# A chunked RWKV-7 recurrence: Y as blocks on a 128x128 diagonal, one product per pair of heads for X and T, another order of the work

## The chip, the core and the metric

The kernel is one program on one core of a Trainium2 chip. A core has five engines that run their own instruction streams and meet only at semaphores: TensorE (PE, the matrix array), VectorE (DVE), ScalarE (ACT), GpSimd (POOL) and SyncE (SP, which here only issues DMAs). TensorE writes its results to PSUM, eight banks of 128 partitions by 512 fp32 numbers; DVE and ACT copy them from there to SBUF. The metric is the device time of one execution in microseconds. Before the change it was 2288.89 us, the median of three (2284.65 to 2291.32).

## The reference, cut to what matters

The program is a decoder trunk of two layers for 512 tokens of 1024 channels. The change touches only the time mixing of the first layer, a recurrence over 16 heads of 64 channels:

```python
def step(S, inp):
    r_t, d_t, k_t, v_t, kk_t, akk_t = inp
    s_kk = jnp.einsum('bhvk,bhk->bhv', S, kk_t)
    S = S * d_t[:, :, None, :] - s_kk[..., None] * akk_t[:, :, None, :] + v_t[..., None] * k_t[:, :, None, :]
    return S, jnp.einsum('bhvk,bhk->bhv', S, r_t)

S0 = jnp.zeros((B, N_HEADS, HEAD_DIM, HEAD_DIM), F32)
_, o = lax.scan(step, S0, (tm(r_h), tm(decay), tm(k_h), tm(v_h), tm(kk), tm(kk * a_h)))
```

Everything else (memory cross-attention, the block-sparse attention of the second layer, 32 experts in each layer, the norms) is computed as before by both kernels.

## The kernel before

The 512 tokens are cut into 8 chunks (`CH`) of 64 (`L`), and the state S is carried from chunk to chunk. Inside a chunk the recurrence is a triangular system. Its matrix X is strictly triangular, so the inverse I + X + X^2 + ... is built from squarings: T starts as I + X, and five times X becomes X times X and T becomes T + X T. The kernel holds X and its transpose Y, since the array multiplies by the transpose of the operand that it holds as weights.

The 16 heads stand as 8 pairs: one head of a pair in partitions 0 to 63, the other in 64 to 127. Four pairs make a group `g`, and there are two groups, so that one can be copied while the other is multiplied. Group g has the PSUM banks 4g to 4g+3: the Gram products and the state (4g), X (4g+1), Y and the product with T (4g+2), and the right side, the solution and the output (4g+3).

All PE work of this stage before the change is in 64x64 quarters of the array. `both_ways` (L2187 and L2189) issues two products for each head, one `across` that writes the other half of the partitions and one `own` that writes the same half, so that all four quarters have work. `each_head` (L2174) issues only own ones, so two quarters work. Each product in fp32 shows as two records of the trace, a transpose through the array's transpose mode (elsewhere in the program, L2001, L2420, L2519) as one.

For chunk c PE does, in this order and for both groups: `square(0)`, the right side of chunk c-1, `square(1)` and `times(1)`, the solution of chunk c-1 (`solved`), `square(2)` and `times(2)`, output and state of chunk c-1 (`out_and_state`, L2277 and L2280), `square(3)`, `times(3)` and `ahead_b` (Gram products of the next chunk L2207, and transposes of beta and kappa by products with the identity L2212), `square(4)`, `times(4)`, `ahead_k` (the transpose of X and more Gram products), and `times(5)`. After the last chunk a ninth round only finishes chunk 7.

ACT copies X, the transposes, right side, solution and output out of PSUM, in its own fixed order; where the copy crosses to the other half of the partitions it takes two instructions of 64 partitions (`crossed`, L944). DVE copies Y (L1534), adds to T (L1538), masks the Gram products (L1519 to L1528), adds to and decays the state (L1543, L1545) and prepares the next chunk (L1504 to L1511). The order on each engine is written out by hand, and `chunk_steps` counts the same order, so that each wait knows which value of a semaphore it needs. POOL does work on the gates beside the stage. The normalisation of the memory tokens on ACT and DVE (`mem_std` from L918, `mem_scaled` from L1493) stands at the end of the round of chunk 6.

SP issues the load of the memory tokens and of two halves of `mx_wkv` when the last chunk has been prepared, and everything after that behind later marks of PE's progress. When the stage has ended, PE goes on with transposes of the memory tokens (L2331).

## Time and profile before

| | |
|---|---|
| Median of three, and their range | 2288.89 us (2284.65 to 2291.32) |
| The profiled execution's own time | 2291.26 us |
| Its span in the trace | 2289.5 us |
| PE busy | 1942.3 us, 85% of the span |
| DVE, ACT, POOL busy | 851.1, 455.1, 192.7 us |
| Chain that ended last, by engine | PE 63%, DMA 20%, DVE 7%, SP's queue 4%, issue 3% |
| PE L2174 (`each_head`) | 2304 records, 86.4 us busy, mean 221 ns |
| DMA in slices 5 to 8 of 40 (the recurrence) | 1, 12, 5 and 45 GB/s |

Times are microseconds from the start of the span unless marked ns. The recurrence runs from about 234 to 448.5. The duration of a PE record reaches from its start to a modelled end, and records overlap, so how fast products follow one another is read from start times. "Issue" is time in which an engine waited for nothing that the profile shows. The clock column of a window is the granted TensorE clock as a share of 2.4 GHz.

### The profile page before, as it was taken

What the parts mean: (1) busy time and instruction counts of PE and PEld (TensorE: products, weight loads), DVE (VectorE), ACT (ScalarE), POOL (GpSimd) and SP (SyncE); (2) the same over time, 40 slices, a digit from 0 to 9 for tenths busy, and PEclk for the clock granted to TensorE, in tenths of its full rate; (3) what the DMA queues carried; (4) which work ended last, traced back from release to release, by engine and by line L of the source; (5) the groups of instructions that cost most, each with busy time, mean ns of one, the idle gap of its engine ahead of it and who ended that gap; (6) DMA issues with size and microseconds to landing.
All of it is one profiled execution on the core that took longest, in us unless ns stands there. A gap on an engine that the chain in (4) does not pass through costs nothing.

```text
span 2289.5 us, 34156 instructions
## 1 busy us (share of the span) xinstructions
PE 1942.3 (85%) x14412; PEld 1046.5 (46%) x14412; DVE 851.1 (37%) x1608; ACT 455.1 (20%) x1103; POOL 192.7 (8%) x234
## 2 busy tenths in 40 slices
PE   6999777799997888878786999999998888777773
PEld 6843777665845233222232445546855222222221
DVE  6655665483465111000003475761465111000003
ACT  1042665511112010000002004610112110000001
POOL 1000222020000111111110000000000111111110
PEclk9999999999998999899997999999998999999987
DMA  4310001304246999999995222023245999999995
GB/s 149 105 43 1 12 5 45 106 22 147 74 187 238 380 406 401 402 405 411 403 411 212 74 74 74 1 92 141 83 184 207 391 405 401 409 404 404 403 410 206
DMA packets 115942, 510.96 MB, mean 223 GB/s; under 512 B 21552, under 2 KB 22712, under 8 KB 99424
## 3 DMA queue, kind: packets, MB, share of 16 engines
q1 hardware_dynamic: 104688, 492.15, 55.4%
q0 software_dynamic: 10880, 16.81, 2.2%
q8 instruction: 102, 1.67, 0.3%
q14 instruction: 32, 0.26, 0.0%
q10 hardware_dynamic: 240, 0.07, 0.0%
HBM read 503.73 MB, written 24.12 MB: 231 GB/s over the span
## 4 chain that ended last, share of the span: by engine, by line
PE 63%; DMA 20%; DVE 7%; SPq 4%; issue 3%; ACT 2%; ACTq 0%; POOLq 0%; DVEq 0%
DMA big<-in_moe_w 19%; PE ps L2049 13%; PE ps L2584 12%; PE ps L2045 9%; PE ps L2613 4%; SPq L523 4%; PE ps L2174 3%; PE ps L2028 2%; PE ps L2126 2%; PE ps L2385 1%; PE ps L2483 1%; PE ps L2495 1%; PE ps L2346 1%; PE ps L2015 1%; PE ps L2391 1%
## 5 line engine op out<-in xcount | busy, mean ns | idle before, releaser
L2584 PE MATMUL ps<-big 128*64 128x512 f32 x2048 | 479.6, 623 | 63.3 <-DMA big<-in_moe_w 61.7
L2584 PEld LDWEIGHTS ps<-big 128*64 128x64 f32 x2048 | 161.2, 143 | 332.2 <-issue 321.0
L2049 PE MATMUL ps<-big 128*128 128x512 f32 x672 | 289.7, 592 | 0.0
L2613 PE MATMUL ps<-big 128*64 128x512 f32 x1024 | 256.3, 645 | 31.9 <-ACT big L1164 31.9
L1903 DVE SCALAR_TENSOR_TENSOR big<-big,ps 128x256 f32<-128x256 f32 x64 | 26.9, 421 | 523.5 <-ACT big L1157 523.5
L2045 PE MATMUL ps<-big 128*128 128x256 f32 x896 | 195.6, 381 | 6.3 <-DVE big L1387 6.3
L2049 PEld LDWEIGHTS ps<-big 128*128 128x128 f32 x672 | 127.4, 190 | 159.0 <-issue 158.7
L2045 PEld LDWEIGHTS ps<-big 128*128 128x128 f32 x896 | 171.2, 191 | 30.0 <-issue 6.5
L1894 DVE TENSOR_TENSOR big<-ps,gain_ffn 128x512 f32<-128x512 f32 x66 | 45.6, 691 | 357.8 <-PE ps L2619 357.8
L2613 PEld LDWEIGHTS ps<-big 128*64 128x64 f32 x1024 | 76.8, 146 | 170.1 <-issue 136.9
L1157 ACT ACTIVATE big<-ps 128x256 f32<-128x256 f32 x64 | 24.5, 383 | 570.6 <-PE ps L2584 570.6
L759 POOL DMA_INDIRECT scratch<-h_rows,big x34 | 33.0, 971 | 1160.8 <-DVE big L1879 776.6
L944 ACT ACTIVATE big<-ps 64x256 f32<-64x256 f32 x256 | 96.7, 378 | 79.5 <-PE ps L2189 35.5
L2595 PE MATMUL ps<-ident,big 128*128 128x128 f32 x128 | 28.0, 300 | 87.6 <-DVE big L1906 87.6
L2174 PE MATMUL ps<-big 64*64 64x64 f32 x2304 | 86.4, 221 | 10.7 <-issue 10.2
L1168 ACT ACTIVATE big<-ps 128x512 f32<-128x512 f32 x64 | 38.2, 597 | 272.5 <-PE ps L2613 258.6
L2174 PEld LDWEIGHTS ps<-big 64*64 64x64 f32 x2304 | 79.3, 137 | 12.8 <-issue 11.8
L1272 DVE TENSOR_TENSOR big<-ps,big 128x512 f32<-128x512 f32 x112 | 70.7, 683 | 38.2 <-PE ps L2049 38.2
L2595 PEld LDWEIGHTS ps<-ident,big 128*128 128x128 f32 x128 | 12.8, 140 | 142.5 <-DVE big L1906 142.5
L766 POOL DMA_INDIRECT y_rows<-big x64 | 63.9, 998 | 71.0 <-ACT big L1168 53.0
L759 POOL DMA_INDIRECT big<-h_rows,big x34 | 32.7, 962 | 408.9 <-ACT big L1168 369.4
L2189 PE MATMUL ps<-big 64*64 64x64 f32 (+1 forms) x1280 | 61.6, 232 | 2.8 <-issue 2.8
(347 smaller groups left out, 2369.9 us busy)
## 6 DMA issues: line engine op xcount, KB each, us to landing
big<-in_moe_w SPq DMA_DIRECT2D x182, 2048.0 KB, 33.2
big<-in_rw_wrkv SPq DMA_DIRECT2D x12, 1024.0 KB, 5.2
big<-in_mx_wkv SPq DMA_DIRECT2D x12, 1024.0 KB, 5.0
big<-in_moe_w SPq DMA_DIRECT2D x12, 1024.0 KB, 27.2
big<-in_mb_wqkv SPq DMA_DIRECT2D x12, 1024.0 KB, 6.5
big<-in_mx_wq SPq DMA_DIRECT2D x8, 1024.0 KB, 6.3
big<-in_mx_wo SPq DMA_DIRECT2D x8, 1024.0 KB, 5.1
big<-in_moe_w SPq DMA_DIRECT2D x16, 512.0 KB
```

The lines of the kernel that those rows point to most:

```text
L523: sp.dma_start(w13[b][:, s], src.rearrange("o p k n -> (o p) k n")).then_inc(e_w[l][3 * b + s], 16)
L759: pool.indirect_dma_start(hg[b], None, h_rows[l], bass.IndirectOffsetOnAxis(ap=idx_rows[0:BR, n_block:n_block + 1], axis=0), bounds_check= ...
L766: pool.indirect_dma_start(y_rows[l], bass.IndirectOffsetOnAxis(ap=idx_y[:, n_block:n_block + 1], axis=0), y[b], None, bounds_check=4 * T - ...
L944: ins = A(dst[to], src[at], ACT.Copy, scale=scale)
L1272: ins = V.tensor_tensor(x[:, t, cols], bank(s + (m, i))[:], x[:, t, cols], ALU.add)
L2028: ins = mm(d[:], lhsT=lhs[:, k, t * P:(t + 1) * P], rhs=w[:, k, :], start=k == 0, stop=k == KT - 1)
L2045: ins = mm(d[:, j * 256:(j + 1) * 256], lhsT=quarter(w)[:, k, at], rhs=acts[:, k], start=k == 0, stop=k == 3)
L2049: ins = mm(d[:], lhsT=acts[:, k, i * P:(i + 1) * P], rhs=quarter(w)[:, k], start=k == 0, stop=k == 3)
L2174: ins = mm(dst[r, q * width:(q + 1) * width], lhsT=lhs[r, q], rhs=rhs(r, q), start=i == 0, stop=i == len(terms) - 1)
L2189: o = mm(dst_o[r, q * width_o:(q + 1) * width_o], lhsT=lhs_o[r, q], rhs=rhs_o(r, q), start=True, stop=True)
L2584: ins = mm(ps[2 + b][half * BR:(half + 1) * BR, :], lhsT=hgT[b][:, k], rhs=w13[set_][:, :, k, half * 256:(half + 1) * 256], start=k == 0, ...
L2613: ins = mm(ps[5 + b][half * BR:(half + 1) * BR, :], lhsT=hT[b][:, c0:c0 + BR], rhs=w2[set_][:, f, half * HB:(half + 1) * HB], start=f == 0 ...
```

## The change

Y is now held as 128x128 matrices, one per pair, with the two heads' 64x64 matrices on the diagonal and zeros elsewhere (`Yb`, two copies, cleared once). X and T of a chunk lie beside each other (`XT`). One full-array product per pair with Y as weights (`paired`) then makes the next X and Y's product with T for both heads at once: 128 columns wide for levels 1 to 3, 64 columns where only X (level 0) or only T (levels 4 and 5) is wanted. The next Y is made by `power`, two 64x64 products per pair. Transposes are done on whole pairs in transpose mode: X for the first Y (`y0`), and beta with kappa (`beta_kappa`), 4 instructions each instead of 8 and 16 products. ACT now copies Y and its powers, DVE copies X. The right side shares its buffer with the solution (`ru`). The work of chunk c-1 is interleaved with the `power` products: those of c-1 use the quarters that `power` leaves free. The decay of the state moves behind the product for T of level 4 on DVE, and `mem_std` and `mem_scaled` move from the end of round 6 to the end of round 7.

```diff
-        pe += of(c, "xy1") + behind("rhs") + of(c, "xy2", "t2") + behind("u") + of(c, "xy3", "t3") + behind("s", "o")
-        pe += of(c, "xy4", "t4") + ahead("gram_b", "turned") + of(c, "y5", "t5") + ahead("y0", "gram_k") + of(c, "t6")
+        pe += of(c, "y1") + behind("rhs") + of(c, "x1", "y2") + behind("u") + of(c, "xt2", "y3") + behind("s", "o")
+        pe += of(c, "xt3", "y4") + ahead("gram_b") + of(c, "xt4", "y5", "t5") + ahead("y0", "gram_k", "turned") + of(c, "t6")
...
+            def blocks_out(y, src, across):
+
+                for h in range(2):
+                    to = slice(h * L, (h + 1) * L)
+                    at = slice((1 - h) * L, (2 - h) * L) if across else to
+                    ins = A(y[to, :, h, :], src[at], ACT.Copy)
+                return ins
+
+            def power_out(g, c, i):
+                wait_pe(act, g, c, f"y{i}")
+                blocks_out(y_of(g, i), half_bank(g, 1), i != 3).then_inc(act_done[g], 1)
...
+            def turned_out(g, c):
+                wait_pe(act, g, c, "turned")
+                for i, (name, scale) in enumerate((("bt", -1.0), ("kt", 1.0))):
+                    for h in range(2):
+                        ins = A(groups[g][name][c % 2][h * L:(h + 1) * L], by_head(g, 3, i)[:, :, h, :], ACT.Copy, scale=scale)
+                    ins.then_inc(act_done[g], 1)
...
-                if c == CH - 2:
+                if c == CH - 1:
                     mem_std()
...
+            def x_out(g, c, i):
+                wait_pe(dve, g, c, f"xt{i}" if i > 1 else "x1")
+                V.tensor_copy(groups[g]["XT"][c % 2][:, :, 0, :], both_of(g)[:, :, 0, :]).then_inc(dve_done[g], 1)
...
+            def power(g, c, i, q, across=True):
+
+                X, Y = groups[g]["XT"][c % 2], y_of(g, i - 1)
+                for h, (r, other) in enumerate(half_rows):
+                    ins = mm(ps[4 * g + 1][other if across else r, q * L:(q + 1) * L], lhsT=X[r, q, 0], rhs=Y[r, q, h], start=True,
+                             stop=True)
+                return ins
...
+            def paired(g, c, i, what):
+
+                Y, XT, dst = y_of(g, i), groups[g]["XT"][c % 2], ps[4 * g + 2]
                 for q in range(GP):
+                    if what == "xt":
+                        out_, rhs = dst[:, q * P:(q + 1) * P], XT[:, q].rearrange("p s t -> p (s t)")
+                    else:
+                        s_ = what == "t"
+                        out_, rhs = dst[:, q * P + s_ * L:q * P + (s_ + 1) * L], XT[:, q, int(s_)]
+                    ins = mm(out_, lhsT=Y[:, q].rearrange("p s t -> p (s t)"), rhs=rhs, start=True, stop=True)
+                ins.then_inc(pe_done[g], 1)
...
+            def y0(g, c):
+                for q in range(GP):
+                    ins = nc.tensor.transpose(ps[4 * g + 1][0:L, q * P:(q + 1) * P], groups[g]["XT"][c % 2][:, q, 0, :], ident[:])
+                ins.then_inc(pe_done[g], 1)
...
+            def second_level(g, c):
+
                 b = groups[g]
+                if c < CH:
+                    wait_act(pe, g, c, "y1")
+                    wait_dve(pe, g, c, "x1")
                 if c:
+                    wait_act(pe, g, c - 1, "rhs")
+                    wait_dve(pe, g, c - 1, "t6")
                 for q in range(GP):
+                    if c < CH:
+                        y = power(g, c, 2, q)
+                    if c:
+                        ins = per_pair(g, b["XT"][(c - 1) % 2][:, :, 1, :], b["ru"], ps[4 * g + 3], q)
+                if c < CH:
+                    y.then_inc(pe_done[g], 1)
+                if c:
+                    ins.then_inc(pe_done[g], 1)
+                if c < CH:
+                    paired(g, c, 1, "xt")
...
+            def fourth_level(g, c):
+
+                wait_act(pe, g, c, "y3")
+                wait_dve(pe, g, c, "t3")
+                if c + 1 < CH:
+                    wait_dve(pe, g, c + 1, "beta")
+                for q in range(GP):
+                    if c + 1 < CH:
+                        ins = gram(g, c + 1, "beta", q)
+                    if q < 2:
+                        power(g, c, 4, 2 * q)
+                        y = power(g, c, 4, 2 * q + 1)
...
+            def fifth_level(g, c):
+
+                wait_act(pe, g, c, "y4")
+                wait_dve(pe, g, c + 1, "bn") if c + 1 < CH else wait_dve(pe, g, c, "t4")
+                for q in range(GP):
+                    if c + 1 < CH and q < 2:
+                        gram(g, c + 1, "kappa", q)
+                    y = power(g, c, 5, q)
+                y.then_inc(pe_done[g], 1)
+                paired(g, c, 4, "t")
+
+            def next_first(g, c):
+                wait_act(pe, g, c - 1, "y5")
+                y0(g, c)
+                for q in range(2, GP):
+                    ins = gram(g, c, "kappa", q)
+                ins.then_inc(pe_done[g], 1)
+                beta_kappa(g, c)
```

The first level does the right side of c-1 (`per_pair` with N and v, and with kk and S) and `power(1)`, then `paired` for X. The third does output and state of c-1 and `power(3)`, then `paired`. All of a level is issued for group 0, then for group 1.

On PE, level 2 of a chunk with the solution of the chunk before it stands, in the kernel before, in these rows (L2187 and L2189 alternate head by head, L2174 is `each_head`; this is the end of one group's square, its product with T, and the two groups' solutions):

```order
L2187 MATMUL ps<-big 64x64
L2189 MATMUL ps<-big 64x64
L2187 MATMUL ps<-big 64x64
L2189 MATMUL ps<-big 64x64
L2174 MATMUL ps<-big 64x64 x8
L2174 MATMUL ps<-big 64x64 [waits dve_done0,act_done0]
L2174 MATMUL ps<-big 64x64 x7
L2174 MATMUL ps<-big 64x64 [waits dve_done1,act_done1]
L2174 MATMUL ps<-big 64x64 x7
```

All of it is in quarters of the array. Now the same level of group 0 and the start of group 1's are (L2204 is `power`, L2211 `per_pair`, L2223 `paired`):

```order
L2204 MATMUL ps<-big 64x64 [waits act_done0,dve_done0]
L2204 MATMUL ps<-big 64x64
L2211 MATMUL ps<-big 64x64 x2
L2204 MATMUL ps<-big 64x64 x2
L2211 MATMUL ps<-big 64x64 x2
L2204 MATMUL ps<-big 64x64 x2
L2211 MATMUL ps<-big 64x64 x2
L2204 MATMUL ps<-big 64x64 x2
L2211 MATMUL ps<-big 64x64 x2
L2223 MATMUL ps<-big 128x128 x4
L2204 MATMUL ps<-big 64x64 [waits act_done1,dve_done1]
```

The solution went into the level itself, the product with T and the one for X became four full-array products, and quarter and full-array products now alternate group by group. At the end of a round, before level 1 of the next chunk, PE's rows now are (L2236 is `y0`, L2230 `gram`, L2241 `beta_kappa`):

```order
L2236 MATMUL ps<-ident,big 64x128 [waits act_done0]
L2236 MATMUL ps<-ident,big 64x128 x3
L2230 MATMUL ps<-big 64x128 x4
L2241 MATMUL ps<-ident,big 128x128 x4
L2236 MATMUL ps<-ident,big 64x128 [waits act_done1]
L2236 MATMUL ps<-ident,big 64x128 x3
L2230 MATMUL ps<-big 64x128 x4
L2241 MATMUL ps<-ident,big 128x128 x4
L2223 MATMUL ps<-big 128x64 [waits dve_done0,act_done0]
L2223 MATMUL ps<-big 128x64 x3
L2223 MATMUL ps<-big 128x64 [waits dve_done1,act_done1]
L2223 MATMUL ps<-big 128x64 x3
```

The transposes of beta and kappa moved here from `ahead_b`, and half of the Gram products of kappa moved up into level 5.

On ACT the start of a round now reads as follows (L954 copies a power of Y, L939 and L940 are the exponentials of the next chunk, L980 the right side). Before, the same place had two copies of X for each group by L944, then the same exponentials and right sides in the same order.

```order
L954 ACTIVATE big<-ps 64x4x64 [waits pe_done0]
L954 ACTIVATE big<-ps 64x4x64
L954 ACTIVATE big<-ps 64x4x64 [waits pe_done1]
L954 ACTIVATE big<-ps 64x4x64
L939 ACTIVATE big<-big 128x256 [waits dve_done0]
L940 ACTIVATE big<-big 128x256
L980 ACTIVATE big<-ps 128x256 [waits pe_done0]
L980 ACTIVATE big<-ps 128x256 [waits pe_done1]
L939 ACTIVATE big<-big 128x256 [waits dve_done1]
L940 ACTIVATE big<-big 128x256
```

What moved is that group 1's copy of Y, which the exponentials and both right sides stand behind on ACT, is released by group 1's level 1, and PE now issues that level after group 0's full-array product.

## Rows read from the trace of the kernel before

**Rows 1.** Windows by chunk: start:end, us, busy (records) of each engine, clock, DMA, GB/s

```profile
237.40:255.80 18.40, 14.03 (x576) 12.96 (x576) 12.81 (x39) 12.68 (x34) 5.09 (x5) 1.00 0.03 5
255.80:281.40 25.60, 20.11 (x864) 18.92 (x865) 15.12 (x43) 15.61 (x42) 5.03 (x4) 1.00 0.02 4
...
359.20:385.10 25.90, 20.27 (x864) 19.10 (x865) 15.19 (x43) 15.50 (x42) 4.91 (x4) 1.00 0.02 4
385.10:417.70 32.60, 22.35 (x864) 21.41 (x864) 15.22 (x43) 16.02 (x43) 4.92 (x4) 0.90 0.46 165
417.70:439.80 22.10, 16.37 (x708) 15.61 (x710) 10.16 (x26) 12.95 (x32) 0.00 (x0) 1.00 0.01 4
439.80:448.50 8.70, 6.35 (x258) 5.80 (x255) 2.13 (x5) 3.04 (x8) 0.00 (x0) 1.00 0.02 4
```

**Rows 2.** Windows of PE alone, from the end of one idle stretch to the next

```profile
328.25:332.30 4.05, 3.71 (x122) 1.00 0.02 4
...
344.20:347.95 3.75, 2.49 (x128) 1.00 0.02 4
```

**Rows 3.** Timeline of PE: start, us, engine, line, operation, idle before it

```profile
324.53 0.21 PE L2189 MATMUL ps<-big 64*64 64x64 f32 x1 [1.08 <-issue]
```

**Rows 4.** DMA queues from 240 to 440: packets, MB, share of 16 engines

```profile
q8 instruction: 50, 0.82, 1.7%
```

**Rows 5.** Windows of all engines while the memory tokens are loaded

```profile
397.00:403.20 6.20, 2.48 (x127) 2.35 (x128) 1.70 (x4) 2.27 (x6) 0.99 (x1) 1.00 1.04 396
403.20:409.80 6.60, 2.70 (x127) 2.46 (x126) 2.60 (x7) 1.51 (x4) 0.00 (x0) 0.88 0.82 301
```

**Rows 6.** Chain that ended last: start, us, what

```profile
333.65 1.69 PE ps L2174 x58
...
1303.91 96.13 PE ps L2049 x224
```

**Rows 7.** Timeline of PE in the attention of layer 1

```profile
1436.21 0.92 PE L2412 MATMUL ps<-big 64*128 64x384 f32 x4
1437.06 0.88 PE L2420 MATMUL ps<-ident,big 128*128 128x128 f32 x6
1437.86 1.13 PE L2412 MATMUL ps<-big 64*128 64x512 f32 x4
1438.92 1.09 PE L2420 MATMUL ps<-ident,big 128*128 128x128 f32 x8
```

**Rows 8.** Timeline of PE at the router of layer 0

```profile
697.45 1.04 PE L2519 MATMUL ps<-ident,big 128*128 128x128 f32 x8
698.32 1.87 PE L2528 MATMUL ps<-big 128*128 128x36 f32 x16
700.03 1.07 PE L2519 MATMUL ps<-ident,big 128*128 128x128 f32 x8
```

**Rows 9.** Timeline of PE at the norms of the keys

```profile
186.60 1.02 PE L2126 MATMUL ps<-big 128*128 128x512 f32 x2
187.55 1.92 PE L2138 MATMUL ps<-big,pick 128*32 128x512 f32 x16
189.41 7.13 PE L2126 MATMUL ps<-big 128*128 128x512 f32 x16
```

**Rows 10.** Groups by line, 246 to 423: shapes, count, busy, mean ns, idle before

```profile
L944 ACT ACTIVATE big<-ps 64x256 f32<-64x256 f32 x210 | 79.3, 378 | 64.0 <-PE ps L2189 30.1 <-PE ps L2277 22.6 <-PE ps L2212 8.0
...
L1538 DVE TENSOR_TENSOR big<-ps,big 128x256 f32<-128x256 f32 x66 | 26.9, 415 | 4.6 <-PE ps L2174 4.3
```

**Rows 11.** Timeline of PE's last product of a square, and of ACT's copy

```profile
336.94 0.22 PE L2189 MATMUL ps<-big 64*64 64x64 f32 x1
337.22 0.77 ACT L944 ACTIVATE big<-ps 64x256 f32<-64x256 f32 x2 [0.53 <-PE ps L2189]
```

**Rows 12.** Timeline of ACT: first and last instruction of the memory norm

```profile
417.23 1.06 ACT L918 ACTIVATE big<-big 128x1024 f32<-128x1024 f32 x1
...
420.73 0.20 ACT L921 ACTIVATE mrstd<-mss 128x2 f32<-128x2 f32 x1
```

374 lines of the change are left out of this document (175 added, 199 removed).

## The prediction, made before the changed kernel had run

> **What bounds the kernel now.** I began with the slices of the page and the windows by chunk. The recurrence lasts from 237.4 to 448.5 us, and a steady chunk takes 129.3 / 5 = 25.86 us (the five windows from 255.8 to 385.1) [rows 1]. PE is busy 20.1 us of it, ACT 15.5, DVE 15.2: no engine is full. So I asked what PE waits for. It stops about every 3.9 us, also in the middle of products that need no new data, and the idle time is "issue" [rows 3]. Windows from one stop to the next hold about 128 PE records each, whether PE was busy 3.71 us of 4.05 or 2.49 of 3.75 [rows 2]. With a weight load for each, 128 records are 256 instructions. The instruction queue moved 50 packets of 16 KB (256 instructions of 64 bytes) in 200 us, one in 4.0 us [rows 4]. I read this as the bound: PE's instructions arrive at one block in 3.83 us (25.86 / 6.75 blocks), and a chunk of 864 records has 6.75 blocks. Where products are long nothing shows: 224 records of 512 columns, 1.75 blocks, run 96.13 us without a gap, 0.43 us each [rows 6]. While memory tokens are loaded at up to 396 GB/s, a block takes 6.2 to 6.6 us, which explains much of chunk 6's 32.6 us [rows 1, 5].
>
> The Trainium skill (Runtime: NRT & Kernel Launch, Instruction fetch mechanics) says that instructions come in blocks of 16 KiB and that crossing a block is mostly hidden. The trace agrees with the blocks and not with the hiding. By the page alone the stops would have another cause and stay; rival C has a price for that from rows.
>
> **Instructions.** Now a group's chunk has 120 products in quarters (40 for the powers, 16 for the right side, 8 for the solution, 40 for output and state, 16 Gram), 24 full-array products and 8 transposes: (120 + 24) x 2 + 8 = 296 records, 592 for both groups, 4.6 blocks. At 3.83 us they need 17.7 us. That bound falls away on average, and what PE must do comes next.
>
> **PE's own time.** In quarters, records start 1.69 / 58 = 0.029 us apart with two quarters in use [rows 6], so a quarter takes one in 0.058 us. Before, a group's chunk has 160 such turns, 18.6 us for both groups. Now:
> - Quarter turns: level 1 16, level 2 8, level 3 24, level 4 16 (Gram products are twice as wide), level 5 8, kappa 8: 80, or 4.64 us.
> - Full-array products: 24, each two records. A record with 128x128 weights takes 0.109 us although it is only 36 columns wide (16 records from 698.32 to 700.03) [rows 8], and so does a transpose (8 from 697.45 to 698.32). So the 64-column products for X and T gain nothing by being narrow: 48 x 0.109 = 5.2 us.
> - Transposes: 8 x 0.109 = 0.87 us.
> Sum 10.7 us, 21.4 for both groups, 2.8 more than before. One product for two heads is no saving here: it replaces products that ran side by side in quarters.
>
> **The changes of shape.** The trace of before has no place where 64x64 quarters and full array alternate. The nearest is the attention, 64-row products against transposes. Its 384-column block takes 0.85 us from start to start, 0.64 of it columns (2 turns at 0.43 x 384 / 512); six transposes take 0.80 for 0.65; the 512-column block 1.06 for 0.86; so going there and back costs 0.20 + 0.15 us [rows 7]. A change of line and of data alone costs nothing: 8 transposes and the next line's first record, same shape, are 0.87 us apart [rows 8]. With long records the price is smaller: 0.95 less 0.86 (two records), and 1.86 less 1.72 (16 in four strips of columns, four turns) [rows 9], 0.23 for there and back. In the new order each chunk has 20 changes in levels 1 to 5 and 6 around the transposes (those of X have 64 columns of weights, a third shape), 26 in all, 20 in chunk 7, 202 in the stage. Bounds: 0.115 and 0.21 each, and zero if the waits cover them. I take 0.175, the attention's mean, since it is nearest in length: 26 x 0.175 = 4.55 us a chunk, 35.4 in the stage.
>
> The Trainium skill (TensorEngine Tiling, Key Properties) has the rule that speaks against this change: a change of tiling mode drains the array. It gives no price. By this rule, with the rows' price, the stage pays 35.4 us; without the rule nothing, which is rival A.
>
> **What waits then.** A copy starts 0.28 us after the start of the last record it needs, 0.2 after its columns [rows 11]. ACT's copies take 0.38 us each, DVE's 0.42 [rows 10]. I laid one steady chunk out, both groups in turn, from the start of level 1:
> - Level 1 takes 0.15 + 0.93 + 0.2 + 0.87 = 2.15 a group, PE is through at 4.3. Group 1's power is ready at 3.1, ACT copies it from 3.3 to 4.1, then the first exponentials to 4.9, then the right side of group 0 to 5.28. Level 2 of group 0 needs that: it starts at 5.45, a stall of 1.15. Before, both squares came first and this copy began earlier.
> - Level 2 ends at 8.67. Level 3 (1.39 in quarters) needs y2, u, t2: ready at 7.24, 7.62, 7.95, no wait. It ends at 13.9, level 4 at 18.2; their copies have 2 us of the other group's work above them.
> - Level 5 of group 1 needs group 1's masks, which DVE ends at 20.3: about 0.5 stall. Level 5 ends at 22.0, transposes and last products for T at 27.45.
> Level 3 is dense: 192 instructions in 1.4 us, then 16 in 1.2, twice; a block inside it lasts 3.2 us against the 3.83 of its successor's arrival. I add 0.4. A steady chunk is 27.85 us, 2.0 more than now.
>
> **The sum**, against the profiled execution:
> - Chunks 1 to 5: 5 x 2.0 = +10.
> - Chunk 0 has no work of a chunk before it. It is 576 records now and 18.4 us [rows 1]; after, 27.45 less 0.94 (level 1), 1.88 (level 3) and 0.35 (its stall is 0.8): 24.3, +5.9.
> - Chunk 6: 27.85, and 2 for the slower blocks while memory loads (some 580 instructions in 14 us, 6.4 us a block), 29.85 against 32.6: -2.75.
> - Chunk 7 has no next chunk, so no transposes (3.75), a fourth level shorter by 0.93, no mask stall: 22.3 against 22.1, +0.2.
> - The last round has the same products, but the memory norm, 3.7 us on ACT (417.23 to 420.93) [rows 12], now stands ahead of its right side; about 2.7 us of products cover it: +1.
> The sum is +14.3: 2291.26 + 14.3 = 2305.6 in a run like the profiled one, which lay 2.4 us over the median. Against the median: 2303 us. DMA moves 4 to 5 GB/s in the steady stage [rows 1], so nothing loads ahead that could absorb a shift, and later loads wait for PE: the end moves by the full amount.
>
> **Rivals.**
> A. Changes of shape are cheap. For it: the array may drain while it waits anyway, and rows 9 are lower. Against: rows 7 show the price where nothing else waits. At zero the sum is 14.3 - 35.4 = -21, 2268 us; at half price 2285. It decides from 14.3 / 202 = 0.07 below my price, under 0.105 us a change; the lower bound of the rows, 0.115, still leaves +2.
> B. ACT's fixed order becomes the bound. Each of five levels waits for a copy, as level 2 does, 0.4 us more: +2 a chunk, +16: 2319. For it: ACT has 44 instructions a chunk. Against: 44 x 0.38 = 17 us of 27.9.
> C. Each block costs its stop whatever PE does: now (25.86 - 20.1) / 6.75 = 0.85, and 4.6 x 0.85 = 3.9 instead of 0.4: +25, 2328. Against: the 96.13 us without a gap.
> D. The stage's end hides in later transfers: no change, 2289. Against: the quiet DMA.
>
> **Chances.** Forecast 0.50, A 0.27, B 0.10, C 0.08, D 0.05. What this kernel's measurement can tell from no change is about 0.3%, 6.9 us. Slower by more: forecast (0.42 of its 0.50), B, C: 0.60. Within: 0.08 of the forecast, 0.07 of A, and D: 0.20. Faster: the rest of A, 0.20. The forecast's own range is 2291 (0.115 a change) to 2310 (0.21). The range for 8 in 10 takes in half-price A and B: 2280 to 2320.
>
> **What would show it.** Right: 592 records a steady chunk; 27 to 29 us for it; "issue" gaps gone in levels 1, 2, 4, 5; from the start of the last quarter record to the first full-array one about 0.2 us beyond its turn; PE waiting for L980 (right side) once a chunk; chunk 0 at 24 us. Wrong: a steady chunk under 25 us, no extra time at a change of shape, or full-array products of 64 columns starting every 0.058 us, which would take 2.5 us off each chunk.

## The result, and the profile after

The changed kernel takes 2293.77 us (median of 20 runs, 2288.49 to 2299.62) where the kernel before, on the same chips, takes 2288.44 us (20 runs, 2284.65 to 2292.17). The ratio is 1.0023, with an interval of 1.0016 to 1.0029: 5.3 us slower, 0.23%. The forecast was 2303 us, inside a range of 2280 to 2320, and slower by more than 0.3%. The direction holds; the size, 5.3 us, is well under the sum's +14.3 and inside the 0.3% that the prediction called no change. With 20 runs of each it can be told from nothing all the same.

The windows by chunk of the changed kernel, cut where level 1 of a chunk starts (start:end, us, busy and records of PE, PEld, DVE, ACT and POOL, clock, DMA share, GB/s). The first row is what stands ahead of chunk 0's level 1, the last one the last round.

```profile
230.72:238.73 8.01, 7.69 (x80) 5.95 (x80) 6.12 (x16) 2.62 (x7) 5.03 (x4) 0.79 0.15 34
238.73:262.22 23.49, 22.79 (x337) 20.02 (x336) 11.99 (x34) 14.67 (x41) 4.92 (x4) 1.00 0.01 2
262.22:289.17 26.95, 25.60 (x594) 22.91 (x593) 14.72 (x42) 16.28 (x45) 4.92 (x4) 1.00 0.01 3
262.22:397.28 135.06, 128.22 (x2962) 114.62 (x2961) 73.61 (x210) 81.36 (x221) 24.62 (x20) 1.00 0.01 3
397.28:424.99 27.71, 26.06 (x593) 23.27 (x593) 14.82 (x42) 16.26 (x45) 4.92 (x4) 1.00 0.51 192
424.99:446.85 21.86, 21.50 (x514) 19.79 (x513) 9.83 (x26) 13.12 (x33) 0.00 (x0) 1.00 0.01 3
446.85:454.56 7.71, 6.24 (x257) 5.85 (x257) 3.96 (x10) 4.70 (x12) 0.00 (x0) 1.00 0.02 4
```

These answer to [rows 1]. A steady chunk, 135.06 / 5 = 27.0 us, has 592 records where there were 864, and PE is busy in 25.6 us of it where it was in 20.1 of 25.86. The idle time fell from 5.7 to 1.35 us a chunk, and the work rose by 5.5: the change trades PE's waiting for instructions (5.1 of the 5.7 us by the view of waits of the kernel before) against PE's own time, at a small loss. The stage ends at 454.56 instead of 448.54. Chunk by chunk:

| | before, us | after, us | difference | forecast |
|---|---|---|---|---|
| First Gram product to level 1 of chunk 0 | 7.1 | 8.0 | +0.9 | none |
| Chunk 0 | 18.4 | 23.5 | +5.1 | +5.9 |
| Chunks 1 to 5 | 129.3 | 135.1 | +5.8 | +10 |
| Chunk 6 | 32.6 | 27.7 | -4.9 | -2.75 |
| Chunk 7 | 22.1 | 21.9 | -0.2 | +0.2 |
| Last round | 8.7 | 7.7 | -1.0 | +1 |

With a start 0.4 us later these are the 6.0 us of the stage. (The marks of the kernel before stand at round times, so each row is good to 0.1 or 0.2 us.)

The load of instructions, from the DMA queues between 240 and 440, answers to [rows 4] (packets, MB, share of 16 engines):

```profile
q8 instruction: 34, 0.56, 1.1%
```

34 packets instead of 50. Over five steady chunks no stop of PE is put down to "issue" any more. What PE and its weight loads (PEld) waited for in them, from the view of waits (engine, line, releaser: total us, times, longest):

```profile
PEld ps L2204 <- ACT big L980: 5.4, 5, 1.1
PE ps L2204 <- DVE big L1506: 4.8, 5, 1.0
...
PE ps L2230 <- DVE big L1523: 1.9, 5, 0.4
```

One stop of 0.97 us a chunk stands ahead of level 2 of group 0. The row of PE names DVE's L1506, the row of its weight load ACT's L980, the copy of the right side, and I read L980 as the one that came last: ACT's rows show it behind the exponentials (start, us, engine, line, shapes).

```profile
265.84 0.38 ACT L954 ACTIVATE big<-ps 64x256 f32<-64x256 f32 x1
266.24 0.42 ACT L939 ACTIVATE big<-big 128x256 f32<-128x256 f32 x1
266.56 0.40 ACT L940 ACTIVATE big<-big 128x256 f32<-128x256 f32 x1
266.87 0.64 ACT L980 ACTIVATE big<-ps 128x256 f32<-128x256 f32 x2
```

The second L980 starts some 0.3 us behind the first, so the first ends near 267.2, and level 2 starts at 267.49. (With all pairs split, below, the same stop is put down to L980 itself.) The other stop, 0.38 us a chunk, is level 5 of group 1 waiting for its masks (L1523). Both are where the forecast had them, at 1.15 and 0.5. The view counts idle time from the modelled end of a record; counted as the forecast did, from the last turn to the next product, they are 1.2 and 0.6 us.

The changes of shape are read from starts in PE's timeline (start, us, engine, line, idle before). The first product of each piece of level 1 and level 2 of group 0, and of group 1 behind it, and of the quarter piece of level 4:

```profile
262.22 0.27 PE L2211 MATMUL ps<-big 64*64 64x64 f32 x2
...
263.30 1.10 PE L2223 MATMUL ps<-big 128*128 128x64 f32 x8
264.34 0.27 PE L2211 MATMUL ps<-big 64*64 64x64 f32 x2
...
267.49 0.27 PE L2204 MATMUL ps<-big 64*64 64x64 f32 x2 [0.97 <-DVE big L1506]
...
268.11 1.16 PE L2223 MATMUL ps<-big 128*128 128x128 f32 x8
269.20 0.27 PE L2204 MATMUL ps<-big 64*64 64x64 f32 x2
...
276.21 0.33 PE L2230 MATMUL ps<-big 64*64 64x128 f32 x2
...
277.23 1.16 PE L2223 MATMUL ps<-big 128*128 128x128 f32 x8
```

Level 1 in quarters takes 1.08 us for 16 turns of 0.058 (0.93); the eight full-array records of 64 columns 1.04 for 8 x 0.109 (0.87). Level 2: 0.62 for 8 turns (0.46), and 1.09 for eight records (0.87). So a change costs 0.15 or 0.16 us from quarters to full array and 0.17 to 0.22 back, 0.32 and 0.38 for there and back, where [rows 7] had 0.35. Behind level 4, whose 16 turns take 1.02 us, it is 0.09. Around the transposes it is less too:

```profile
284.13 0.60 PE L2236 MATMUL ps<-ident,big 128*64 128x128 f32 x4
284.66 0.65 PE L2230 MATMUL ps<-big 64*64 64x128 f32 x8
285.24 0.66 PE L2241 MATMUL ps<-ident,big 128*128 128x128 f32 x4
285.73 0.60 PE L2236 MATMUL ps<-ident,big 128*64 128x128 f32 x4
```

Four transposes or eight records of Gram products are 0.44 or 0.47 us of turns and take 0.53, 0.58 and 0.49: 0.05 to 0.12 a change. All 26 changes together are what the 25.6 busy us hold beyond 21.4 us of turns: 4.2 us, 0.16 each. (Two of them lie under the waits. The kernel without waits, below, has nearly the same sum, 25.5 for 21.4.)

The Trainium skill (TensorEngine Tiling, Key Properties) says that a change of tiling mode drains the array. The trace agrees, and gives the price that the page does not.

### The profile page after: what moved, and what is told of

It is laid out like the page before. It is cut to its first block, busy times and chain, and to the rows that moved or that the text cites. A ratio compares the mean times of both kernels' runs of the same rounds, so it can differ in the third digit from the quotient of the medians.

```text
span 2289.7 us, 29786 instructions
## 1 busy us (share of the span) xinstructions
PE 1980.3 (86%) x12236; PEld 1072.2 (47%) x12236; DVE 849.0 (37%) x1610; ACT 460.8 (20%) x1119; POOL 193.6 (8%) x236
## 4 chain that ended last, share of the span: by engine, by line
PE 62%; DMA 21%; DVE 9%; SPq 4%; ACT 2%; issue 1%; ACTq 0%; POOL 0%; POOLq 0%; DVEq 0%
DMA big<-in_moe_w 19%; PE ps L2655 12%; PE ps L2065 11%; PE ps L2061 9%; PE ps L2684 4%; PE ps L2223 4%; SPq L525 4%; PE ps L2044 2%; PE ps L2142 2%; PE ps L2211 2%; PE ps L2456 1%; PE ps L2204 1%; PE ps L2566 1%; PE ps L2554 1%; PE ps L2031 1%
## 5 line engine op out<-in xcount | busy, mean ns | idle before, releaser
L2065 PEld LDWEIGHTS ps<-big 128*128 128x128 f32 x672 | 127.2, 190 | 160.0 <-issue 158.0
L2061 PEld LDWEIGHTS ps<-big 128*128 128x128 f32 x896 | 171.9, 192 | 30.3 <-issue 6.5
L1158 ACT ACTIVATE big<-ps 128x256 f32<-128x256 f32 x64 | 24.6, 384 | 565.0 <-PE ps L2655 565.0
L2223 PE MATMUL ps<-big 128*128 128x64 f32 (+1 forms) x768 | 106.0, 283 | 0.0
L2223 PEld LDWEIGHTS ps<-big 128*128 128x128 f32 x768 | 92.3, 191 | 6.9 <-issue 2.4
L954 ACT ACTIVATE big<-ps 64x256 f32<-64x256 f32 x160 | 60.6, 379 | 73.1 <-PE ps L2204 67.0
L2204 PE MATMUL ps<-big 64*64 64x64 f32 x1280 | 65.8, 227 | 6.6 <-DVE big L1506 5.8
## 6 DMA issues: line engine op xcount, KB each, us to landing
big<-in_moe_w SPq DMA_DIRECT2D x12, 1024.0 KB, 27.6
```

The costliest lines, as they stand in the source:

```text
L954: ins = A(y[to, :, h, :], src[at], ACT.Copy)
L2061: ins = mm(d[:, j * 256:(j + 1) * 256], lhsT=quarter(w)[:, k, at], rhs=acts[:, k], start=k == 0, stop=k == 3)
L2065: ins = mm(d[:], lhsT=acts[:, k, i * P:(i + 1) * P], rhs=quarter(w)[:, k], start=k == 0, stop=k == 3)
L2204: ins = mm(ps[4 * g + 1][other if across else r, q * L:(q + 1) * L], lhsT=X[r, q, 0], rhs=Y[r, q, h], start=True, stop=True)
L2223: ins = mm(out_, lhsT=Y[:, q].rearrange("p s t -> p (s t)"), rhs=rhs, start=True, stop=True)
```

## Experiments

Each median stands beside that of the kernel before on the same chip. The end of the stage is the first transpose of the memory tokens in the profiled execution: 448.54 before, 454.56 after. It is one execution of each kernel, its chunk 0 starts up to 2.3 us earlier or later than the changed kernel's, and in some of them a chunk ran at a lower granted clock, which is said where it matters.

**Is the narrow full-array product the loss?** Every `paired` product becomes two in the pair's own quarters, 688 records a chunk:

```diff
-                    ins = mm(out_, lhsT=Y[:, q].rearrange("p s t -> p (s t)"), rhs=rhs, start=True, stop=True)
+                    for h, (r, _) in enumerate(half_rows):
+                        ...
+                        ins = mm(out_, lhsT=Y[r, q, h], rhs=rhs, start=True, stop=True)
```

> The changed kernel with every full-array product of X and T issued as two products in quarters of the array (same order, same sums, twice the products: 688 records a steady chunk instead of 592). Theory (changes of shape cost about 0.18 us each, and a record with 128x128 weights 0.109 us however narrow): 20 of the 26 changes go (3.6 us a chunk), the three narrow products of each group cost 8 turns of 0.058 instead of 8 of 0.109 (2.4 us a chunk), instructions need 5.4 blocks x 3.83 = 20.6 us; the wait for the right side grows. A steady chunk of 22 to 23.5 us instead of 26.95, the stage 24 to 35 us shorter, about 2262 us. Rival 1 (the changes of shape overlap with drains that are paid anyway): about 24.5 us a chunk, from the narrow products alone, 2275 us. Rival 2 (PE work, not instructions, bounds such a kernel): 19.4 us of turns would allow a chunk under 21.

Measured: 2275.1 us, ratio 0.9943 (0.9924 to 0.9961), stage end 436.46. 18 us less than the changed kernel, with 16% more records. Its windows (one steady chunk, then five) and its two kinds of stop:

```profile
283.45:308.74 25.29, 21.22 (x696) 19.32 (x696) 14.73 (x43) 16.27 (x45) 4.93 (x4) 1.00 0.02 4
...
259.32:382.30 122.98, 105.46 (x3449) 96.41 (x3448) 73.19 (x211) 81.35 (x221) 24.61 (x20) 1.00 0.02 4
```

```profile
288.12 0.27 PE L2204 MATMUL ps<-big 64*64 64x64 f32 x2 [1.54 <-ACT big L980]
...
296.09 0.40 PE L2211 MATMUL ps<-big 64*64 64x64 f32 x12 [0.92 <-issue]
```

PE's busy time fell from 25.6 to 21.1 us a chunk (105.46 / 5), 4.5 us, and the chunk only from 27.0 to 24.6: 2.1 us came back as idle time, in a longer wait for the right side and in new stops for instructions. The theory missed: it had 6.0 us of work going (3.6 of changes, 2.4 of narrow products), where 4.5 went, and no new stops for instructions. The time is that of the first rival (24.5 us a chunk, 2275 us), but not by its mechanism, which had only the 2.4 us of the narrow products going.

**Would the changes be worth batching?** All quarter pieces of a level for both groups, then both full-array pieces: 16 changes a chunk instead of 26.

```diff
...
+                for i, quarters in ((1, second_level), (2, third_level)):
                     for g in range(2):
+                        quarters(g, c)
+                    if c < CH:
+                        for g in range(2):
+                            paired(g, c, i, "xt")
...
```

> The changed kernel with the quarter products of both groups of a level ahead of the full-array products of both groups. Theory: 10 of 26 changes of shape go, 1.8 us a chunk, and group 1's copy of Y starts 1 us earlier, so the wait for the right side shrinks; but only one full-array piece (0.9 us) is left above a group's copies of X and T (about 1.0 us), which gives 0.1 to 0.4 us back at each level. A steady chunk of 25 to 26 us, the stage 7 to 15 us shorter than the changed kernel's, 2279 to 2287 us. Rival (changes of shape cost nothing by themselves): no gain, the exposed copies make it 1 to 2 us a chunk slower, 2302 us.

Measured: 2316.45 us, ratio 1.0108 (1.008 to 1.0137), some 20 us slower than the changed kernel, where I had expected a gain. Four chunks in a row (cut in level 5), and the stops in the first of them:

```profile
285.54:314.11 28.57, 24.70 (x592) 22.51 (x593) 14.54 (x43) 16.27 (x44) 4.91 (x4) 1.00 0.01 3
314.11:342.80 28.69, 24.90 (x592) 22.55 (x593) 14.52 (x43) 16.27 (x44) 4.91 (x4) 1.00 0.01 3
342.80:372.82 30.02, 27.69 (x592) 25.24 (x593) 14.57 (x43) 16.27 (x44) 4.94 (x4) 0.89 0.01 3
372.82:404.65 31.83, 27.89 (x593) 24.96 (x593) 14.55 (x43) 16.27 (x44) 4.90 (x4) 0.89 0.01 3
```

```profile
285.54 0.33 PE L2230 MATMUL ps<-big 64*64 64x128 f32 x2 [1.17 <-DVE big L1523]
287.32 0.33 PE L2230 MATMUL ps<-big 64*64 64x128 f32 x2 [1.09 <-DVE big L1523]
305.81 0.38 PE L2211 MATMUL ps<-big 64*64 64x64 f32 x9 [1.53 <-issue]
```

PE's busy time did fall, by 0.9 and 0.7 us in the first two chunks, under 0.1 for each change taken out. But a group's copy no longer has the other group's full-array piece above it, so both groups now wait for masks, and level 3 of both groups, 384 instructions without a long product between them, outruns the instructions. In the later chunks the granted clock is 0.89 of 2.4 GHz, so for part of them the lower of the two levels was granted, and PE's busy time is 3 us longer. What made the clock fall isn't settled: the two chunks before it have the same work and the same idle time at 1.00. Cut at level 1, five of chunks 0 to 6 ran at 0.85 to 0.89 and took 3 to 6 us more than the changed kernel's; the two at 1.00 took 26.8 and 28.6 us, where the changed kernel has 27.0. So, as far as these chunks show it, the exposed copies and stops explain the smaller part of the 24.5 us by which the stage grew, and the run prices the batching only at full clock: no gain, 0.7 us a chunk on the mean of two, which is the rival's direction. That changes of shape cost nothing, its premise, the fallen busy time denies.

**Was the kernel before bound by instructions?** The kernel before without 14 of the 16 products with the identity in each group's chunk:

```diff
                     for p in range(2 * (q % 2), 2 * (q % 2) + 2):
+                        if c and (q < 3 or p < 3):
+                            continue
```

> The kernel before without 14 of the 16 products that transpose beta and kappa, in each group and each chunk after the first (this part of the computation is left out; the copies by ACT stay). They run in quarters that the Gram products leave free: 16 turns beside 16, so PE's time stays. They are 56 records, 112 instructions, 0.44 of a block a chunk. Theory (instructions arrive at one block in 3.83 us and bound the kernel before): 1.7 us a chunk less, 7 chunks, 12 us less, 2277 us. Rival (the stops have another cause, or PE's turns bound it): at most 0.06 us a group, under 1 us in all.

Measured: 2276.25 us, ratio 0.9945 (0.9923 to 0.9966), 11.7 us less, stage end 439.21. One place of `out_and_state` in two chunks, 23.56 us apart, still behind stops:

```profile
292.59 0.27 PE L2279 MATMUL ps<-big 64*64 64x64 f32 x2 [0.97 <-issue]
...
316.15 0.27 PE L2279 MATMUL ps<-big 64*64 64x64 f32 x1 [1.57 <-issue]
```

808 records are 6.3 blocks, and 23.56 / 6.3 = 3.7 us a block, as [rows 2] and [rows 4] had it. These products filled turns that the Gram products left free, and taking them out shortened the stage by what their instructions were priced at (12 us expected). The bound is shown.

**How much room is under that bound now?** The powers of levels 1 and 4 twice, 656 records:

```diff
+                        power(g, c, 1, q)
                         y = power(g, c, 1, q)
...
                 for q in range(GP):
+                    power(g, c, 4, 2 * (q % 2))
+                    y = power(g, c, 4, 2 * (q % 2) + 1)
                     if c + 1 < CH:
                         ins = gram(g, c + 1, "beta", q)
-                    if q < 2:
-                        power(g, c, 4, 2 * q)
-                        y = power(g, c, 4, 2 * q + 1)
...
```

> The changed kernel with the powers of Y of levels 1 and 4 issued twice (the same result written twice), in quarters that are free beside the right side and the Gram products: 64 records more a chunk (656 instead of 592, 5.1 blocks), no turn more. Theory (the changed kernel is bound by PE's own time and changes of shape, no longer by instructions, 5.1 x 3.83 = 19.6 us): no change, within 2 us of the changed kernel. Rival (each block costs a stop of 0.85 us whatever PE does): 0.5 blocks x 0.85 = 0.4 us a chunk, +3.4 us. Rival (records in free quarters are not free): 16 turns of 0.058 us a group, 1.9 us a chunk, +15 us.

Measured: 2301.63 us, ratio 1.005 (1.0035 to 1.0065), stage end 459.77: 5.2 us more in the stage than the changed kernel, 6 to 8 in all (by the ratios or by the medians).

```profile
317.91:345.18 27.27, 25.81 (x657) 23.23 (x656) 14.73 (x42) 16.27 (x45) 4.93 (x4) 1.00 0.01 4
```

This steady chunk is 0.3 us longer, PE's busy time by 0.2 of it, and no stop for instructions stands in it; the mean of five is 27.5, 0.5 longer. Level 1, with 16 records more a group, takes 1.09 us a group for 1.08. Level 4 takes 1.12 for 1.02, but there the edit also puts the powers ahead of the Gram products. In chunks 0 and 7 the doubled powers have no other work beside them and do take turns (level 4 of chunk 7: 1.08 us a group for 0.61), which "no turn more" had overlooked: 1.7 us of the stage. Chunk 6, with the memory load beside it, rose by 1.3 (29.0 against 27.7), with one stop of 1.37 us. My "no change, within 2 us" was too low, and the first rival (0.4 us a chunk) is nearer in size; but its stops are not there, so the step tested holds: at 4.6 to 5.1 blocks a steady chunk isn't bound by instructions.

**Moving copies, with all pairs split.** ACT copies each group's right side directly behind its first power, the exponentials of group 1 go behind the solutions, and DVE does level 2 before it prepares the next chunk:

```diff
-                if c < CH:
-                    for g in range(2):
+                for g in range(2):
+                    if c < CH:
                         power_out(g, c, 1)
-                if c + 1 < CH:
-                    exponentials(0, c + 1)
-                if c:
-                    for g in range(2):
+                    if c:
                         solve_out(g, c - 1, "rhs")
                 if c + 1 < CH:
-                    exponentials(1, c + 1)
+                    exponentials(0, c + 1)
...
                         solve_out(g, c - 1, "u")
+                if c + 1 < CH:
+                    exponentials(1, c + 1)
```

> The split kernel (full-array products of X and T as two products in quarters) with another order on ACT and DVE: ACT copies each group's right side directly behind its Y of level 1, ahead of the exponentials, and makes group 1's exponentials after the solutions; DVE adds level 2 of both groups before it prepares the next chunk. Theory (what is left in the split kernel is the wait for the right side, 1.54 us and a drain a chunk, then instructions at 5.4 blocks x 3.83 = 20.6 us): 24.6 us a chunk become 22.3 to 23.5, 8 to 16 us less than the 2275 of the split kernel, 2259 to 2267 us. Rival (instruction supply already sets 24.6 us, since two dense stretches a chunk outrun it): the wait moves into issue gaps, less than 3 us gained.

Measured: 2274.17 us, ratio 0.9939 (0.9923 to 0.9956), stage end 434.57. The wait for the right side is gone; in one steady chunk waits for masks (1.30 and 0.67) and stops for instructions (1.16 and 0.65) stand in its place. Four steady chunks at full clock take 24.1 us each instead of 24.6, the one before them 26.8 at a granted clock of 0.94. The total is the rival's (less than 3 us gained), and half of its mechanism: the wait moved into issue gaps and into waits for masks.

**The same order with the changed kernel's products.**

> The changed kernel with only that other order on ACT and DVE, full-array products kept. Theory: the wait for the right side (0.97 us and most of a drain, once a chunk) goes, the masks of the next chunk come later on DVE and may give 0.5 us back: 26.95 us a chunk become about 26, the stage 4 to 8 us shorter than the changed kernel's, 2286 to 2290 us, which would be no slower than the kernel before. Rival (another copy is late directly behind the right side): no gain.

Measured: 2292.62 us, ratio 1.0024 (1.0013 to 1.0035), stage end 454.31: no gain in the total, as the rival had it. The wait moved: a steady chunk takes 26.7 us instead of 27.0, with this stop in place of the one for the right side.

```profile
280.27 0.33 PE L2227 MATMUL ps<-big 64*64 64x128 f32 x2 [1.05 <-DVE big L1522]
```

One chunk of the profiled execution is 3.1 us longer, with the same work and the same idle time as the chunk before it, at a lower granted clock; the end of the stage holds these 3.1 us.

```profile
261.98:288.66 26.68, 25.57 (x593) 22.88 (x592) 15.73 (x42) 16.34 (x45) 4.91 (x4) 1.00 0.01 3
288.66:318.45 29.79, 28.68 (x593) 25.22 (x593) 15.73 (x42) 16.97 (x46) 4.92 (x4) 0.89 0.01 3
```

**The memory norm, moved alone, in either kernel.** Late in the kernel before, as below, and early in the changed one, the same lines the other way round:

```diff
-                if c == CH - 2:
+                if c == CH - 1:
                     mem_std()
...
-                if c == CH - 2:
+                if c == CH - 1:
                     mem_scaled(0)
```

> The kernel before with the memory norm on ACT and DVE moved from the end of round 6 to the end of round 7, as the change does. In the trace of before, PE waits 2.27 us in chunk 7 for a right side whose copy stands behind the norm on ACT (3.7 us). Theory: this wait goes and the last round, whose products cover most of the norm, pays under 1 us: 1 to 2.3 us less, 2286 to 2287 us. The forecast for the change had +1 us for the last round and nothing gained in chunk 7: then 2289.

> The changed kernel with the memory norm put back to the end of round 6. Theory: chunk 7 pays the wait again, 1 to 3 us more than the changed kernel, 2295 to 2297 us. Rival (the place of the norm hides beside PE's longer chunks): no difference from 2293.8.

Measured: the kernel before with it late 2285.36 us, ratio 0.9991 (0.9978 to 1.0004), stage end 1.2 us earlier; the changed kernel with it early 2296.31 us, 1.0034 (1.0017 to 1.0051), stage end 1.75 us later. In the latter a wait of 2.25 us appears in chunk 7, where the changed kernel has 0.36:

```profile
430.12 0.27 PE L2204 MATMUL ps<-big 64*64 64x64 f32 x2 [2.25 <-DVE big L1535]
```

The row of its weight load names ACT's L980, the right side (2.4 us), as in the changed kernel. The kernel before had the like, 2.27 us at 423.06, put down to ACT's copy of the right side. In the last round the norm costs little: 7.46 us with it early, 7.71 with it late.

```profile
448.85:456.31 7.46, 6.03 (x257) 5.78 (x257) 2.31 (x6) 3.05 (x8) 0.00 (x0) 1.00 0.02 4
```

So the move gains some 1.6 us in the stage (1.9 of wait in chunk 7 less 0.25 in the last round). The ends of the stage, 1.2 and 1.75 us, say the same only roughly, since the run with the norm early began chunk 0 1.2 us sooner and had a granted clock of 0.93 in chunk 7. Neither total can tell the move from nothing: the intervals of the two changed kernels, 1.0017 to 1.0051 and 1.0016 to 1.0029, overlap.

**The masks early as well.** DVE masks beta's products ahead of X and T of level 4, and PE's fifth level waits for T of level 4 instead:

```diff
                 for g in range(2):
+                    if c + 1 < CH:
+                        masked_b(g, c + 1)
                     if c < CH:
...
-                    if c + 1 < CH:
-                        masked_b(g, c + 1)
```

With all pairs split, with only the narrow ones split (64 columns: X of level 0, T of the last two), and with none:

> The split kernel in the other order, and DVE makes a group's masks of the next chunk (3 operations) ahead of its X and T of level 4, so that level 5 does not wait for them: in the run before, these waits were 0.4 to 1.3 and 0.67 us a chunk. Theory (the waits, not the instruction supply, hold about 1.5 us of each chunk): 24.2 us a chunk become 23 to 23.5, 5 to 9 us less, ratio to the kernel before 0.990 to 0.992. Rival (5.4 blocks a chunk with two dense stretches already set about 24): the waits turn into issue gaps, ratio 0.994.

> As the previous one, but only the narrow full-array products (X alone in level 1, T alone in levels 5 and 6) are two products in quarters; those for X and T together stay full-array. 640 records and about 19 changes of shape a chunk. Theory (0.19 us a change, 0.109 us for each record with 128x128 weights): against the fully split kernel 13 changes more, 2.4 us, less 0.06 x 6 = 0.4 us since a wide full-array piece is 0.87 and two quarters 0.93, less whatever issue gaps vanish: 1 to 2 us a chunk slower than it, ratio about 0.996. Rival (instruction supply is what holds the split kernel): as fast as it or faster, ratio 0.990 or under.

> The changed kernel with full-array products, the other order on ACT and DVE, and the masks early. Theory: the mask wait of 1.05 us a chunk that the order alone put in place of the wait for the right side goes, 26.7 become 25.7 us a chunk, about 7 us less than with the order alone, ratio 0.999 to 1.000. Then the changed kernel was slower than the kernel before by its two waits; what is left beside it is 21.4 us of turns and 4.6 us of changes. Rival (the next copy is late again): ratio 1.002.

And the narrow split alone, in the changed kernel's order:

> The changed kernel in its own order, with only the narrow full-array products as two in quarters. Theory: 3 pieces a group of 0.87 us become 0.46 (2.5 us a chunk), 7 changes of shape go (1.3 us), and since level 1 gets shorter the wait for the right side grows by 0.5 to 1.5 us: 24 to 25.5 us a chunk, 10 to 20 us less than the changed kernel, 2274 to 2284 us. Rival (a record with 128x128 weights is not held by its weights here, 0.058 us when narrow): only the changes, under 9 us.

| | records a chunk | chunk, us | stage end | median, us | ratio |
|---|---|---|---|---|---|
| All split, masks early | 688 | 23.4 | 428.07 | 2272.32 | 0.9937 (0.9921 to 0.9954) |
| Narrow split, masks early | 640 | 23.5 | 429.94 | 2266.76 | 0.9914 (0.9896 to 0.9932) |
| None split, masks early | 592 | 25.6 | 446.75 | 2286.26 | 0.9994 (0.9983 to 1.0004) |
| Narrow split, changed kernel's order | 640 | 25.1 | 445.06 | 2280.86 | 0.9968 (0.9958 to 0.9979) |

With none split the chunk and the ratio came out as expected, and so did the narrow split in the changed kernel's order (one chunk of its profile, 27.6 us at a granted clock of 0.94, is left out of its 25.1, and its stage began 2.3 us late). The two others missed. With all split the chunk is in the range expected (23 to 23.5), but the ratio is the rival's 0.994: stops put down to instructions hold 1.6 us a chunk, waits for T 0.7. The narrow split with masks early was expected 1 to 2 us a chunk slower than all split, ratio 0.996; it is as fast, 23.5 for 23.4, and its stops for instructions are 0.3 us a chunk. That is its rival: instruction supply holds the fully split kernel.

Five steady chunks of the kernel with none split, then of the one with the narrow ones split:

```profile
263.39:391.60 128.21, 127.72 (x2961) 114.34 (x2960) 78.04 (x210) 81.90 (x221) 25.01 (x20) 1.00 0.01 3
```

```profile
259.78:377.40 117.62, 113.04 (x3208) 99.87 (x3208) 77.22 (x211) 81.73 (x221) 24.91 (x20) 1.00 0.02 4
```

With none split PE is busy all the time, 25.54 of 25.64 us a chunk: this is the changed kernel's PE time without its 1.35 us of waits, and neither the order nor the waits can bring it lower. With the narrow ones split it is 22.6 of 23.5: three of six products per pair leave the full array, where they take 0.109 us a record, and levels 1 and 5 lose their changes. The narrow products were worth 2.5 us and the seven changes, at 0.16 each, 1.1 us; 2.9 us of busy time went. In the changed kernel's order the same split saves 1.9 us a chunk, with waits for the right side (1.60) and the masks (0.99) growing; with the order and the masks it saves 2.1. The kernel of the second row, narrow split and masks early, beats both kernels: 20 us, 0.9%, under the kernel before. With none split, the kernel is level with the kernel before (0.9994), so the changed kernel is the slower one by its two waits.

Splitting all has the shortest stage and still a median 5.6 us above that of splitting the narrow ones (four runs of each, and the intervals of the two ratios overlap). In the profiled runs of the two the first expert product starts at 710.3 and 710.5 us, so the lead of 1.9 us in the stage was lost by then; between 598 and 610 us the first ran at a granted clock of 0.86 and the second at 1.00, which may be where. The rest went between there and the end, and why stays open.

## Why the prediction was right in direction and wrong in size

**The bound before** was read rightly: one block of 256 instructions in about 3.8 us, shown by the kernel with fewer products of the identity (11.7 us less). The Trainium skill (Runtime: NRT & Kernel Launch, Instruction fetch mechanics) calls the crossing mostly hidden; in the kernel before 5.1 of 5.7 us of idle time a chunk are put down to it, and the measurement decides.

**PE's own time** was right: 21.4 us of turns a chunk, with 64-column full-array records bound by their weights (1.04 us for eight). What the forecast said would show it wrong, such records starting every 0.058 us, did not appear.

**The changes of shape** were right in kind and close in size: 0.175 was taken, 0.16 is the mean, 0.15 to 0.22 in the levels and 0.05 to 0.12 around the transposes. That is 4.2 us a chunk instead of 4.55. Rival A needed under 0.105 on the whole and fell; taking the changes out together with the narrow full-array products gave 18 us back. Not all of the 0.16 goes with the shape, though. In the batched kernel the 16 full-array records of two groups in a row (300.02 to 302.07), with one change behind them, take 2.05 us for 1.74 of turns. And level 1 of both groups takes 4.2 us with none split and 3.0 with the narrow ones split (masks early in both), of which 0.8 is the narrow products: 0.1 for each of its four changes. The runs don't part the change of shape from the change of piece any further.

**The waits** came at both places and in the size forecast: 1.2 and 0.6 us from the last turn to the next product, where 1.15 and 0.5 were taken (0.97 and 0.38 by the view). Rival B, ACT's order at every level, fell: three other levels have no wait.

**The steps that failed** are terms of the sum, which gave +14.3 where the stage shows +6.0:
- *"I add 0.4"* for the dense level 3. Steady chunks show no stop for instructions at all: 2.0 us over five chunks. The 17.7 us of blocks lie in a chunk of 27, and one dense piece of 192 instructions does not exhaust what is ahead; 384 in a row do, as batching showed. Most of the rest of the 4.2 us by which chunks 1 to 5 were overrated is the price of a change, 0.16 for 0.175 at 26 places, 2.0 us.
- *"and 2 for the slower blocks while memory loads"*, chunk 6. It is 27.7, only 0.75 over a steady chunk, with one stop:

```profile
416.84 0.32 PE L2230 MATMUL ps<-big 64*64 64x128 f32 x2 [0.68 <-issue]
```

  I read it so: the margin that takes 4.6 blocks through a steady chunk also covers most of the slow ones. With 656 records instead of 592 the one stop of chunk 6 is twice as long, 1.37 us. Of the 2.15 us by which chunk 6 was overrated, this term has 1.25 and the steady chunk's error 0.9. The difference of -4.9 us has one more open part: the kernel before had a granted clock of 0.90 in its chunk 6 [rows 1], the changed one 1.00, and no run shows what that is worth where PE waits for instructions.
- *The last round, +1.* It came to -1.0. The memory norm costs it 0.25 us (7.71 for 7.46 with the norm early) and not 1. And the round of the kernel before held a stop for instructions, which I had not looked for; in the changed kernel the round has none:

```profile
447.19 0.27 PE L2277 MATMUL ps<-big 64*64 64x64 f32 x2 [1.30 <-issue]
```

  What the norm had held up before, a copy in chunk 7 for 2.27 us, was in neither term: chunk 7 was laid out by hand without it, and its +0.2 came to -0.2.
- Chunk 0 was 0.8 too high. Its 26 changes at 0.175 for 0.16 are 0.4 of it.
- *Left out:* the work before chunk 0, +0.9 us and a start 0.4 later. The transposes stand there without another chunk's work, and the granted clock is 0.79 of 2.4 GHz, partly the lower level, as before (0.76 from 230.33 to 237.44).

I read the one-sided error so: every unknown was charged at a stage whose margin had just grown, and with a third fewer instructions the same disturbances no longer reach PE. Rival C is the extreme of that mistake, and fell. The direction is in part luck: the +1.2 us of a steady chunk is what is left of +5.5 of work and -4.4 of idle time, and without its two waits the changed kernel is level with the kernel before.

**The end moves in full** held within a few us: +6.0 in the stage, +5.3 in all. Over the experiments the shift of the stage's end and that of the total, against the kernel before, agree within 3.1 us in all but one: -12.1 and -12.9 with all split, -9.3 and -11.7 with fewer products, +30.6 and +28.5 batched, -18.6 and -19.9 for the best one; the exception is all split with masks early, -20.5 and -14.3. A single pair of profiles can mislead here: those of the two kernels have spans of 2289.5 and 2289.7 us, since in the changed one the experts of layer 0 took 4.1 us less for the same number of products.

```profile
735.49:1212.93 477.44, 386.06 (x1808) 138.04 (x1810) 47.43 (x93) 42.27 (x93) 62.82 (x64) 0.96 1.00 399
```

In the kernel before the same stretch is 481.54 us at 396 GB/s and a granted clock of 0.94. The medians of 20 don't show such a gain. Rival D, nothing at the end, is refused by the interval of the ratio.

## What to carry to other kernels

- Count instructions as well as products: where short products come close together, their number per block sets the pace and idle time reads "issue" in places that need no data, and cutting records helps until PE's own time is the bound. Of the kernels tried here the one with 640 records a chunk was best, 864 were bound by instructions, 688 still stopped for them 1.6 us a chunk, and 592 (masks early) left PE busy all the time.
- A product over the whole array in place of products in quarters lost where it moved 64 columns under 128x128 weights (0.109 us a record) and was no measurable loss in the total at 128 columns.
- Each change between the two shapes came to some 0.16 us on the mean, so put as few as possible into a level, but not at the price of the work that covers the other group's copies.
- Where PE waits for several engines in turn, moving one copy moves the wait (order alone: 0.3 us a chunk); only when the last of them was moved did the time come back (1.0 us a chunk more).
- Look at the granted clock of each chunk before ends of a stage are compared: one chunk at 0.89 was 3.1 us here.

## What the runs showed of the hardware that I had not expected

- A change of shape costs by its direction and neighbours: 0.15 or 0.16 us from quarters to the full array (0.09 behind level 4), 0.17 to 0.22 back, 0.05 to 0.12 beside transposes; taking one out gave back about 0.1.
- 192 instructions in a dense piece passed without a stop, 384 stopped PE for 1.53 us.
- Of 64 records added in quarters that were free in a steady chunk, the 16 a group of level 1 cost 0.01 us, the 16 a group of level 4, where the order changed too, 0.10.
- With the same instructions, two chunks of the batched kernel ran at a granted clock of 1.00 and the next two at 0.89, and PE's busy time rose from 24.8 to 27.8 us. With only the order on ACT and DVE changed, one chunk of five did the same, 25.6 to 28.7 us of busy time.
